# Experts of 129 to 192 tokens in one job instead of two, and layer 0's small parameters loaded as single rows

### What does this kernel compute?

```python
def swiglu(h, w_gate, w_up, w_down):
    return (jax.nn.silu(h @ w_gate) * (h @ w_up)) @ w_down
...
def moe_swiglu(h, w_router, e_gate, e_up, e_down):
...
    gates = jnp.sum(jax.nn.one_hot(top_idx, N_EXPERTS, dtype=jnp.float32) * top_w[..., None], axis=1)
    out = jnp.zeros_like(t)
    for e in range(N_EXPERTS):
        out = out + gates[:, e:e + 1].astype(t.dtype) * swiglu(t, e_gate[e], e_up[e], e_down[e])
    return out.reshape(B, S, D)
...
    for l in range(DEPTH):
        h = rmsnorm(x, norm_mix[l])
        z = h @ w_in[l]
...
        x = x + mixed @ w_out[l]
        h = rmsnorm(x, norm_ffn[l])
        i = l // 2
        if l % 2 == 0:
            x = x + swiglu(h, ffn_gate[i], ffn_up[i], ffn_down[i])
        else:
            x = x + moe_swiglu(h, w_router[i], e_gate[i], e_up[i], e_down[i])
```

### What does the change do?

Experts with 129 to 192 tokens take one job of a third kind, `tailed`. The first 128 tokens go through three matmuls for each block as in a wide job; up to 64 more are packed and go through two matmuls for the same block, while its granule is in place. The tail has its own gather, folds, SiLU, product, split and, at the end of the job, its own copy and scatter. A second job remains for experts above 192 tokens. For layer 0 the gain of the first norm, the q and k norm gains and the sinks are loaded as single rows into one partition and spread over the partitions by matmuls with a row of ones; the gains of the mixer's output are loaded later, and the large constants follow the third granule instead of the second.

```diff
-NJ = 12
+NJ = 10
 HALFP = P // 2
+SLOTS = 2 * P
+FULL = P + HALFP
...
+TAIL_ACT, TAIL_DVE, TAIL_PE = 4 * JF + 3, 2 * JF + 7, 2 * JF + 5
...
+        growrow = pflat[0:1, 0:1024]
+        qkrow = pflat[0:1, 1024:1160]
+        onerow = pflat[0:1, 1280:1408]
...
+        xtail = hflat[:, 2 * KD * P:3 * KD * P].rearrange("p (k s v) -> p k s v", k=KD, v=2)
+        xtailP = hflat[:, 2 * KD * P:3 * KD * P].rearrange("p (k c) -> p k c", k=KD)
...
-                    if b + i == 1:
+                    if b + i == 2:
                         sp.dma_start(cst[:, P:C_N], consts[:, P:C_N]).then_inc(in_c, 16)
...
-            def mix_params(l):
+            def qk_params(l):
                 pool.dma_start(qkgain[:, 0:NQ, :], q_norm[l].partition_broadcast(P).unsqueeze(1)
                                .broadcast_to([P, NQ, HEAD])).then_inc(in_mix, 16)
                 pool.dma_start(qkgain[:, NQ:NH, :], k_norm[l].partition_broadcast(P).unsqueeze(1)
                                .broadcast_to([P, NKV, HEAD])).then_inc(in_mix, 16)
                 pool.dma_start(sinks[:], sink[l].partition_broadcast(P)).then_inc(in_mix, 16)
+            def fmix_params(l):
                 for a in range(2):
                     pool.dma_start(fmixW[64 * a:64 * a + 64, :, 64 * a:64 * a + 64],
                                    w_fmix[l].rearrange("(c two) i o -> two i c o", two=2)[a]).then_inc(in_mix, 16)
@@ -387,12 +412,13 @@
                 pool.dma_start(gain2[:, 0:DA], g_attn_out[l].partition_broadcast(P)).then_inc(in_gain2, 16)
                 pool.dma_start(gain2[:, DA:D], g_fourier_out[l].partition_broadcast(P)).then_inc(in_gain2, 16)
-            mix_params(0)
+            fmix_params(0)
+            pool.wait_ge(zc_s, 6)
             gains2(0)
-            pool.wait_ge(h_s, 2 * TT)
             gain(norm_ffn[0])
             pool.wait_ge(h_s, 4 * TT)
-            mix_params(1)
+            qk_params(1)
+            fmix_params(1)
             gains2(1)
...
+            def spread_gain():
+                pe.wait_ge(one_set, 1)
+                pe.wait_ge(in_gain0, 16)
+                for c in range(2):
+                    mm(bank[6 + c][:], onerow, growrow[:, c * 512:(c + 1) * 512], True, True).then_inc(gb_s, 1)
+            def spread_qk():
+                pe.wait_ge(in_qkrow, 48)
+                mm(bank[6][:, 0:136], onerow, qkrow, True, True).then_inc(qkb_s, 1)
             def mix(l):
                 base = mix_base[l]
+                if l == 0:
+                    spread_gain()
                 norm_T(3 * l)
+                if l == 0:
+                    spread_qk()
                 project(base, (4, 5), True, False, 3 * l)
                 project(base + 1, (4, 5), False, True, 3 * l)
+                if l == 0:
...
+            def tailed(n, after_gate0, before_last, y_free, tokens):
+                base, n7 = n * JOBG + moe_base, n * JF
+                def main(w, half, to_bank, first=False):
+                    for b in range(4):
+                        k = 4 * half + b
+                        if first:
+                            tokens(k)
+                        mm3(bank[to_bank][:], xT[:, k, :, 0], xT[:, k, :, 1], *w[b], half == 0 and b == 0,
+                            half == 1 and b == 3)
+                def extra(w, half, to_bank):
+                    for b in range(4):
+                        k = 4 * half + b
+                        mm(bank[to_bank][:], xtailP[:, k, :], w[b][0], half == 0 and b == 0, False)
+                        m = mm(bank[to_bank][:], xtailP[:, k, :], w[b][1], False, half == 1 and b == 3)
+                    m.then_inc(w_used, 1)
+                def blocks(i):
+                    return [block_of((moe_base + i) % SPL, b) for b in range(4)]
+                def proj(g, i, half, to_bank):
+                    pe.wait_ge(lo_ready, g + 1)
+                    main(blocks(i), half, to_bank)
+                    extra(blocks(i), half, to_bank + 1)
+                def fold_T(rows_, to_bank):
+                    for b in range(4):
+                        m = mm(bank[to_bank][:, b * HALFP:(b + 1) * HALFP], rows_[:, b * P:(b + 1) * P], fold, True, True)
+                    m.then_inc(tl_pe, 1)
+                def gate_T(j):
+                    pe.wait_ge(tl_act, n * TAIL_ACT + 4 * j + 2)
+                    fold_T(gcopy, 1)
+                def up_T(j):
+                    pe.wait_ge(tl_act, n * TAIL_ACT + 4 * j + 4)
+                    fold_T(ucopy, 3)
+                def down2(j, g, i, half, first, last):
+                    pe.wait_ge(lo_ready, g + 1)
+                    pe.wait_ge(mo.lo, (n7 + j) * 2 + 2)
+                    w = blocks(i)
+                    for kk in range(2):
+                        for c in range(2):
+                            b = 2 * half + kk
+                            mm3(bank[4 + c][:], actThi[:, 0, b, :], actTlo[:, 0, b, :], *w[2 * kk + c],
+                                first and half == 0 and kk == 0, last and half == 1 and kk == 1)
+                    pe.wait_ge(tl_dve, n * TAIL_DVE + 2 * j + 5)
+                    for kk in range(2):
+                        for c in range(2):
+                            b = 2 * half + kk
+                            mm(bank[6 + c][:], atailK[:, b, :], w[2 * kk + c][0], first and half == 0 and kk == 0, False)
+                            m = mm(bank[6 + c][:], atailK[:, b, :], w[2 * kk + c][1], False, last and half == 1 and kk == 1)
+                    m.then_inc(w_used, 1)
+                pe.wait_ge(lo_ready, base + 1)
+                main(blocks(0), 0, 0, True)
+                pe.wait_ge(tl_dve, n * TAIL_DVE + 2)
+                for k in range(KD):
+                    for t in range(TT):
+                        m = mm(bank[3][:, k * HALFP:(k + 1) * HALFP], hs[:, t, k * P:(k + 1) * P], selGT[:, t, :],
+                               t == 0, t == TT - 1)
+                m.then_inc(tl_pe, 1)
+                pe.wait_ge(lo_ready, base + 2)
+                main(blocks(1), 1, 0, True)
+                pe.wait_ge(tl_dve, n * TAIL_DVE + 3)
+                extra(blocks(0), 0, 1)
+                extra(blocks(1), 1, 1)
+                after_gate0()
+                proj(base + 2, 2, 0, 2)
+                gate_T(0)
+                proj(base + 3, 3, 1, 2)
+                def body(j, first):
+                    g = base + 4 + j * 6
+                    pe.wait_ge(mo.silu, (n7 + j + 1) * 2)
+                    pe.wait_ge(tl_act, n * TAIL_ACT + 4 * j + 3)
+                    proj(g, 4, 0, 0)
+                    act_T(mo, 1, n7 + j)
+                    up_T(j)
+                    proj(g + 1, 5, 1, 0)
+                    down2(j, g + 2, 6, 0, first, False)
+                    down2(j, g + 3, 7, 1, False, False)
+                    proj(g + 4, 8, 0, 2)
+                    gate_T(j + 1)
+                    proj(g + 5, 9, 1, 2)
+                y_free()
+                body(0, True)
+                with pe.Fori(1, JF - 1) as j:
+                    body(j, False)
+                j = JF - 1
+                before_last(0)
+                act_T(mo, 1, n7 + j)
+                up_T(j)
+                pe.wait_ge(tl_act, n * TAIL_ACT + 4 * j + 3)
+                before_last(1)
+                for half in range(2):
+                    down2(j, base + JOBG - 2 + half, JOBG - 2 + half, half, False, True)
+                pe.wait_ge(xlo_s, (n + 1) * 2 + 2)
+                pe.wait_ge(tl_act, n * TAIL_ACT + TAIL_ACT)
+                scatter(selST, ytail, 0, tl_pe)
+                pe.wait_ge(tl_dve, n * TAIL_DVE + TAIL_DVE)
...
-            act.dma_start(gain1[:], norm_mix[0].partition_broadcast(P)).then_inc(in_gain0, 16)
+            act.dma_start(growrow, norm_mix[0:1, :]).then_inc(in_gain0, 16)
+            for v, at_, n in ((q_norm, 0, HEAD), (k_norm, HEAD, HEAD), (sink, 2 * HEAD, NQ)):
+                act.dma_start(qkrow[:, at_:at_ + n], v[0:1, :]).then_inc(in_qkrow, 16)
...
+                if l == 0:
+                    act.wait_ge(qkb_s, 1)
+                    spread = lambda a, h: bank[6][:, a:a + HEAD].unsqueeze(1).broadcast_to([P, h, HEAD])
+                    copy(qkgain[:, 0:NQ, :], spread(0, NQ), qkc_s)
+                    copy(qkgain[:, NQ:NH, :], spread(HEAD, NKV), qkc_s)
+                    copy(sinks[:], bank[6][:, 2 * HEAD:2 * HEAD + NQ], qkc_s)
...
+            def tailed(n, lap0, start, before_last):
+                base, n7 = n * JOBG + moe_base, n * JF
+                def sp_(i, extra=0, count=1):
+                    split_hi(base + i + extra * 6, moe_base + i, lap0 + i // RAW + extra, count)
+                def up_rows(j):
+                    act.wait_ge(w_used, base + 4 + j * 6)
+                    copy(ucopy, bank[3][:], tl_act)
+                def gates(j, granules):
+                    act.wait_ge(w_used, granules)
+                    nc.scalar.activation(actg[:, 0, :], bank[0][:], ACT.Silu).then_inc(mo.silu, 2)
```

(193 more changed lines are left out.)

38 lines of the change are left out of this document (27 added, 11 removed).

### What does the profiler show before the change?

The page is one execution under the profiler, slowest core; times in us unless marked ns, Lnnn a source line. Parts: engine busy times, 40 slices in busy tenths (PEclk is TensorE's granted clock), DMA queues, the critical chain, the costliest instruction groups (busy, mean ns, idle before and its releaser), DMA issues.

```text
span 1637.7 us, 20091 instructions
## 1 busy us (share of the span) xinstructions
PE 1506.3 (92%) x6752; PEld 1170.9 (72%) x6753; DVE 1150.7 (70%) x931; ACT 977.5 (60%) x889; POOL 15.4 (1%) x28
## 2 busy tenths in 40 slices
PE   2988999998977998999999999999999999999997
PEld 2777888886765666667887887666667888666665
DVE  3555544445645777877887987877877987877777
ACT  2444334334623776767776776667676676667665
POOL 1010000000000000000000000000000000000000
PEclk8989999999997999999999999999999999999899
DMA  9535655553303999999898898899899898999896
GB/s 224 190 57 141 225 180 181 202 181 116 103 2 128 336 395 367 345 395 373 328 365 320 328 370 318 328 394 391 321 393 366 327 371 324 336 395 389 295 394 266
DMA packets 199800, 469.20 MB, mean 287 GB/s; under 512 B 7536, under 2 KB 9712, under 8 KB 199648
## 3 DMA queue, kind: packets, MB, share of 16 engines
q1 hardware_dynamic: 198368, 464.76, 77.0%
q0 software_dynamic: 1264, 3.58, 2.3%
q10 hardware_dynamic: 144, 0.52, 0.1%
HBM read 467.79 MB, written 1.05 MB: 286 GB/s over the span
## 4 chain that ended last, share of the span: by engine, by line
PE 62%; DMA 13%; DVE 12%; ACT 6%; issue 6%; SPq 0%; ACTq 0%; DVEq 0%
PE bank L416 60%; DMA raw<-in_e_gate_dram 8%; DVE wlo L1082 8%; ACT whi L803 5%; DMA raw<-in_e_down_dram 4%; DMA raw<-in_w_in_dram 2%; PE bank L566 1%; DVE hT L1082 1%; PE bank L437 1%; DVE probs L1397 0%; DVE probs L1082 0%; DVE actT L1082 0%; SPq L287 0%; DVE xs L1082 0%; PE bank L529 0%
## 5 line engine op out<-in xcount | busy, mean ns | idle before, releaser
L1082 DVE TENSOR_TENSOR wlo<-raw,whi 128x2048 fp32r<-128x2048 f32 x404 | 921.4, 2291 | 337.1 <-ACT whi L803 335.4
L803 ACT ACTIVATE whi<-raw 128x2048 fp32r<-128x2048 f32 x404 | 770.0, 1915 | 375.8 <-PE bank L416 254.5
L416 PE MATMUL bank<-whi,hT 128*128 128x512 f32 (+1 forms) x2112 | 742.2, 403 | 47.1 <-DVE wlo L1082 33.0
L416 PE MATMUL bank<-wlo,hT 128*128 128x512 f32 (+1 forms) x1392 | 548.7, 394 | 0.0
L416 PEld LDWEIGHTS bank<-whi,hT 128*128 128x128 f32 x2112 | 404.7, 193 | 155.4 <-DVE wlo L1082 64.8
L416 PEld LDWEIGHTS bank<-wlo,hT 128*128 128x128 f32 x1392 | 268.7, 193 | 51.9 <-issue 2.1
L416 PE MATMUL bank<-whi,actT 128*128 128x512 f32 x752 | 265.0, 407 | 17.6 <-DVE actT L1082 17.6
L416 PEld LDWEIGHTS bank<-whi,actT 128*128 128x128 f32 x752 | 142.4, 189 | 66.7 <-issue 23.5
L416 PE MATMUL bank<-wlo,actT 128*128 128x512 f32 x472 | 187.2, 397 | 0.0
L416 PE MATMUL bank<-raw,zs 128*128 128x512 f32 x288 | 129.9, 594 | 0.0
L416 PEld LDWEIGHTS bank<-wlo,actT 128*128 128x128 f32 x472 | 89.9, 190 | 22.6 <-issue 4.3
(11 more groups left out here) (148 smaller groups left out, 617.9 us busy)
## 6 DMA issues: line engine op xcount, KB each, us to landing
raw<-in_e_gate_dram SPq DMA_DIRECT2D x128, 1024.0 KB, 8.8
raw<-in_e_up_dram SPq DMA_DIRECT2D x126, 1024.0 KB, 9.1
raw<-in_e_down_dram SPq DMA_DIRECT2D x126, 1024.0 KB, 7.0
raw<-in_ffn_gate_dram SPq DMA_DIRECT2D x14, 1024.0 KB, 5.1
raw<-in_ffn_up_dram SPq DMA_DIRECT2D x14, 1024.0 KB, 5.0
raw<-in_ffn_down_dram SPq DMA_DIRECT2D x14, 1024.0 KB, 4.8
raw<-in_w_in_dram SPq DMA_DIRECT2D x10, 1024.0 KB, 12.9
raw<-in_w_out_dram SPq DMA_DIRECT2D x8, 1024.0 KB, 8.6
```

The lines of the kernel that those rows point to most:

```text
L416: return nc.tensor.matmul(o, a, b, start=start, stop=stop)
L803: nc.scalar.activation(whi[:, off % SPL, :], raw[:, off % RAW, :], ACT.Copy).then_inc(hi_ready, count)
L1082: return nc.vector.tensor_tensor(o, a, b, op)
```

### How fast was the old version?

| what | value |
|---|---|
| time, median of 3 (lowest to highest) | 1640.92 us (1635.85 to 1642.28) |
| profiled execution, own time | 1639.5 us |
| its span | 1637.7 us |
| mean granted TensorE clock | 0.973 |
| TensorE busy | 1506.3 us, 92% |
| VectorE busy | 1150.7 us, 70% |
| ScalarE busy | 977.5 us, 60% |
| DMA | 469.20 MB, mean 287 GB/s |
| loads of `e_gate` granules | 128, that is nine jobs of 14 and 2 ahead |
| matmuls that read `raw` (packed jobs alone, 48 in each) | 288, that is six packed jobs; the other three are wide, the last job is packed |

### What was predicted before the run?

The weight stream, about 390 GB/s, was taken to pace packed jobs and TensorE wide ones. From 1640.9 us, 24 us off the experts' stage and 8 us off the start gave 1609 us, range 1597 to 1622.

### What happened to the run time?

Change in run time: +2.4%.

The changed kernel took 1676.76 us (median, 1672.17 to 1679.91) beside 1638.38 us (1630.04 to 1642.28) for the kernel before: ratio 1.0245, 95% interval 1.0212 to 1.0278. Slower by 38 us, where 30 us less were forecast.

A forecast was written before the change was run, and what follows sets the result against it.

The forecast's parts named there:

- One packed job less: Experts' stage: the expert above 128 tokens needs no second, packed job, which removes 122.4 us from the path.
- The tail: One wide job: added matmuls 76 us, folds 12 us, gather about 3, scatter 3.6, exposed copies and add about 3; together 98 us.
- The experts' stage: Nine jobs of 42 weight granules: one packed job removed, work added to one wide job, a fall of about 24 us.
- The sum: Whole kernel: 1640.9 us before, minus 24 us in the experts' stage and 8 us at the start, gives 1609 us.
- The start: Kernel's beginning: most small packets of broadcast parameters go and constants follow one more granule; counted as 8 us saved.
- the landing of the first granule: Kernel's start: the first weight granule, split at 28.89 us before, should land some 10 us sooner.
- The constants: Kernel's start: VectorE's trigonometry waits for them until 36.86 us; they now follow one more granule, about 2.7 us.
- The strongest way to the slower side: Tailed job's seven chunks: tail's ScalarE and VectorE chain waits behind weight splits; 59 us return, 1668 us; slower given 0.03.

The follow-up runs named there:

- run 362: Not a follow-up run: the words say TensorE had run 362 matmuls in 80 us of a wide job.

### Why was the prediction wrong: the work was counted, the code that describes it was not?

The main cause of the slowdown is that the third kind of job made VectorE's loop of jobs too long to stay in place. It grew from 164 to 283 instructions (counted in the program), and from then on VectorE fetched code at the boundaries between jobs, some 7 to 13 us each time, while weights, ScalarE and TensorE stood behind it. With VectorE's loop written in 179 instructions and the work unchanged, the kernel fell from 1676.76 to 1621.66 us, 55 us and below the kernel before. And 116 instructions that are never run, put into the loop of the kernel before, cost 70 us (1636.36 to 1706.54), while 16 cost nothing (1638.69, ratio 1.0012 with an interval of 0.9989 to 1.0036). ScalarE's loop grew as well, from 139 to 212 instructions, but ScalarE had no such stop in the jobs after the change (none above 1.5 us).

This agrees with the Trainium skill, "Runtime: NRT & Kernel Launch", section "Instruction fetch mechanics": a taken branch whose target isn't in the current two-page window forces a fetch of the target page before execution goes on. The same section gives most engines 32 KiB, 512 instructions, in blocks of 16 KiB. There the measurement differs and decides: VectorE's code came in packets of 8192 bytes, and a loop of 283 instructions in the program's count no longer stayed in place, where one of 183 did.

Point by point:

- One packed job less was to save 122.4 us: held. Its load went away (469.20 to 424.80 MB), and by its place in the list it had taken 118.3 us. The last job of a list takes the drain of the kernel, before as after; it took 131.0 us before and 127.1 us in the changed kernel with VectorE's loop short.
- The tail was to add 98 us to a wide job: held. With VectorE's loop short the tailed job took 225.2 us and a wide one 130.2, a difference of 95.0 us. In 80 us inside the tailed job TensorE ran 380 matmuls without a gap, 0.21 us each, as it had run 362 of them in 80 us of a wide job.
- The experts' stage was to fall by 24 us: this is the step that failed. It rose by 56.7 us (40.4 us of span lost although the first job began 16.3 us sooner). Between the two lie 81 us. The spans of the changed kernel and of the one with VectorE's loop short, 1678.1 and 1619.8 us, put 58 us of that on VectorE's code. The rest is in the main TensorE's: its loop had grown from 516 to 1012 instructions, and in the kernel with VectorE's loop short the first job is 5.6 us and the job behind the tail 18.9 us longer than before, together 24.5 us. At the first job TensorE's way into the code took one branch of 6.1 us before and two, of 6.2 and 5.1 us, in this kernel. Behind the tail TensorE stood for 14.52 us waiting for nothing that the profile shows, with five packets of code and no weights; three branches of its sequencer took 12.15 us of that. With TensorE's loop cut from 1012 to 726 instructions, the three took 4.1 us, that gap became 6.50 us and the kernel took 1610.31 us.
- The sum went by work and by waits between engines, on the assumption that each boundary between jobs costs what it did before. No term stood for what a third copy of the code does to jobs of the other two kinds. The page before had the hint: its code queues had 24 packets in all, for a loop that was run nine times, so the loop had stayed in place, and nothing said by how much.
- The start was to give 8 us: right in kind, half in size. Put alone into the kernel before, it gave 15.7 us (1636.36 to 1620.63, ratio 0.9913 with an interval of 0.988 to 0.9945). The mis-sized term is the landing of the first granule, taken to come some 10 us sooner: in the changed kernel its split began at 11.95 us instead of 28.89, 16.9 us sooner. The constants, which release the second split, came as much sooner, at 20.31 us instead of 36.86, though they follow one more granule. Without the broadcasts the DMA engines moved 386 GB/s from 10 to 20 us where they had moved 29, which pays for the further granule.
- The strongest way to the slower side was to be the tail's chain of ScalarE and VectorE standing behind weight splits inside the chunks, 59 us. It did not occur: TensorE was busy for 80.00 of 80 us there. The kernel came out slower by another way, outside the tailed job, in jobs that the change had left alone.

A stop costs more or less than itself. In a packed job, which the weight stream paces, VectorE's stops of 10.3 and 10.8 us came through as 9 to 11 us. A wide job lost 6 to 7 us. Behind the tailed job VectorE's stop ran beside TensorE's: making VectorE's loop short took only 0.7 us off that job (139.4 to 138.7). And TensorE's clock falls in such gaps: from 900 to 920 us the mean granted clock was 0.57, between the half and the full level, after TensorE had stood for 7.89 us; the first large matmuls that followed started 0.43 us apart instead of 0.23.

### What carries over to other kernels?

Count the instructions of each engine's hottest loop over all its branches, also those rarely or never taken: a new special case is paid by every pass through the loop once the loop no longer stays in place. The sign of it is a wait of an engine for nothing the profile shows, right behind a loop head or a branch, or a branch that takes microseconds, together with packets in the code queues; a never-taken branch of two lengths tests it in two runs. The remedy is to share one piece of code among the cases and branch around the parts that differ, and not to unroll the first turn of a loop; here that turned 38 us lost into 28 us gained (1610.31 beside 1637.9 us) with the same work. Of the 28, about 10 are the experts' stage (its jobs add up to 1111.4 us instead of 1121.8) and the rest is in the main the start.

### What did the runs show of the hardware that was not expected?

- VectorE kept a loop of 164, 179 or 183 instructions over all jobs (at most one packet of its queue behind the first job) and fetched one of 283 at every boundary, with three to six packets of 8192 bytes and stops; the first boundary had three in a row, of 4.5, 4.5 and 2.2 us, behind the jump back, behind the reading of the job's kind and behind the jump into the kind. The limit between these was not narrowed down, and how the code lies against the borders of its blocks may matter too.
- TensorE's loop of 1012 instructions in the program's count was kept as long as the tailed kind was not run: behind the first job none of its packets (16,384 bytes each, taken for TensorE's because they coincide with its gaps) came before that job. Then three came inside it without a gap on TensorE, where code runs on in a straight line and each matmul takes 0.2 us, and seven around its end, where three branches took 3.5, 4.7 and 4.0 us.
- Before, from 10 to 20 us, the DMA engines were fully busy and moved 29 GB/s, while the first megabyte of weights waited. Of the first 60 us the queue that carries the broadcast parameters took 29.8% of the engines' time for 1.51 MB; after the change it took 6.2% for 1.18 MB. Single rows and matmuls with a row of ones took the broadcasts' place, for about 5 us of a TensorE that was idle then. The start's edits were not tried one by one, so how much is the broadcasts' and how much the order of the loads' stays open.
